# Loading the weights of the last expert pairs in 4 MB units, with one empty ring place behind the projection

## The chip, the cores and the metric

One core of one Trainium2 chip runs the kernel. The metric is the device time in microseconds; before the change it was 1182.44 us, the median of 3 runs (1182.34 to 1183.41).

## The reference

256 tokens of width 1024 go through a mixer, then a mixture of 32 experts with 4 for each token, then a gated embedding and a norm. The change acts in the expert part.

```
def moe_block(hn, w_router, b_router, w_gate_up, b_gate_up, w_down, b_down):
    ...
    def expert_block(args):
        xb, e = args
        gu = xb @ w_gate_up[e] + b_gate_up[e]
        glu = jnp.minimum(gu[:, ::2], SWIGLU_LIMIT)
        lin = jnp.clip(gu[:, 1::2], -SWIGLU_LIMIT, SWIGLU_LIMIT)
        act = glu * jax.nn.sigmoid(SWIGLU_ALPHA * glu) * (lin + 1.0)
        return act @ w_down[e] + b_down[e]
    ...
h = h + moe_block(rms_norm(h, ffn_norm[i]), ...)
ple_gate = jax.nn.sigmoid(rms_norm(h, ple_norm[i]) @ w_ple_gate[i])
h = h + ple_gate * (p[i] @ w_ple_proj[i])
return rms_norm(h, final_norm)
```

All is float32. w_gate_up has 8 MB for each expert, w_down 4 MB.

## The kernel before

The experts are taken in 16 pairs; each expert of a pair has 64 token slots, in one half of TensorE's columns. For each pair TensorE gathers its tokens by a one-hot product, runs gate/up, adds the previous pair's result to the output (the scatter), transposes the activation and runs down. The weights stream through a ring of ten 2 MB places (16 KB for each partition) on one DMA queue; a load waits until the unit ten places before it has been used. A wide pair takes its weights in units of 4 MB that fill two places, a narrow one in units of 2 MB. Gate/up is wide in pairs 5 to 12, down in pairs 5 to 11; the rows of a wide load lie otherwise over the partitions, so that the gather and the transposes take other columns. Between gate/up and down of pair 12 a unit of one place brings the weights and the input of the embedding's projection, which TensorE runs after down of that pair.

Of the kernel before, what the change touches and what calls it, by code (L numbers as in the profile page):

```python
# [47 lines left out]
GU = 2 * FF // CHUNK  # L48
DN = D // CHUNK
ROWS = 2  # L50
RING = 10
GU_STEPS = 4
DN_STEPS = 2
SLOTS = 64
PAIRS = E // 2
# [100 lines left out]

PROJ_PAIR = 12
WIDE_FROM = 5
def wide(p, kind="gu"):

    return WIDE_FROM <= p <= PROJ_PAIR if kind == "gu" else WIDE_FROM <= p < PROJ_PAIR


def rows_per(p):
# [3 lines left out]
def gu_steps(p):  # L168
    return GU_STEPS // 2 if wide(p) else GU_STEPS


def dn_steps(p):
    return DN_STEPS // 2 if wide(p, "dn") else DN_STEPS


STREAM = []
for _p in range(PAIRS):
    for _s in range(gu_steps(_p)):
        for _h in range(2):
            STREAM += [("gu", _p, _s, _h)] + [None] * wide(_p, "gu")  # L180
    if _p == PROJ_PAIR:
        STREAM.append(("proj", _p, 0, 0))
    for _s in range(dn_steps(_p)):
        for _h in range(2):
            STREAM += [("dn", _p, _s, _h)] + [None] * wide(_p, "dn")
OUTSIDE = ("gu", 0, 2, 1)
STREAM.remove(OUTSIDE)
PLACE = {unit: u for u, unit in enumerate(STREAM) if unit}
# [38 lines left out]
def build(nc, a, out):  # L227
    ctx = ExitStack()
    with ctx:
        def sem(name):  # L230
            return ctx.enter_context(nc.semaphore(name))

        def sb(name, cols, dt=F32):
            return ctx.enter_context(nc.sbuf_tensor(name, [P, cols], dt))
# [4 lines left out]
        slot = [sb(f"slot{n}", 8 * 1024) for n in range(4)]  # L239
# [15 lines left out]
        def halves(s):  # L255

            return [s[:, 4096 * n:4096 * (n + 1)].rearrange("p (k n) -> p k n", k=KT) for n in range(2)]

        job_gu = halves(slot[2]) + halves(slot[3])
        job_dn = halves(down_slot)  # L260
        ring = [t[:, 4096 * n:4096 * (n + 1)] for t in slot + [down_slot] for n in range(2)]
        ring = ring[-1:] + ring[:-1]
        two_slots = [t[:, :] for t in slot + [down_slot]]

        def slot_of(kind, p, step=0, half=0):
            at = PLACE[kind, p, step, half] % RING
            assert (kind, p, step, half) != OUTSIDE
            return two_slots[(at - 1) % RING // 2] if kind != "proj" and wide(p, kind) else ring[at]

        h = h_t[:, :].rearrange("p (t n) -> p t n", t=TT)  # L270
        xnT = xnT_t[:, :].rearrange("p (k n) -> p k n", k=KT)
# [94 lines left out]
        proj = gates_t[:, 2048:4096].rearrange("p (t n) -> p t n", t=TT)  # L366
        xg = gates_t[:, 0:1024].rearrange("p (k s) -> p k s", k=KT)
        actT = gates_t[:, 1024:2048].rearrange("p (k s) -> p k s", k=FT)
        act = fr_t[:, 0:1024]
# [74 lines left out]
        clipped, act_made = sem("glu_clipped"), sem("act_made")  # L444
# [75 lines left out]
        def _(sp):  # L520
# [30 lines left out]
            def load_unit(u):  # L551

                kind, p, step, half = STREAM[u]
                e = 2 * p + half
                if wide(p, kind):
                    rows_of = gu_wide[e][:, step] if kind == "gu" else dn_wide[e][:, step]
                else:
                    rows_of = gu_runs[e][:, step] if kind == "gu" else dn_runs[e][:, step]
                sp.dma_start(slot_of(kind, p, step, half), rows_of).then_inc(ld_unit[u % RING], 16)
# [4 lines left out]
            def half_of(u):  # L564
                return STREAM[u][3]

            def load_half(u, s):

                c = slice(2048 * s, 2048 * (s + 1))
                sp.dma_start(ring[u % RING][:, c], rows_of_unit(*STREAM[u])[:, c]).then_inc(ld_unit[u % RING], 16)  # L570
# [42 lines left out]
            for u in range(RING, N_UNITS):  # L613
                if STREAM[u] is None:
                    continue
                kind, p, step, half = STREAM[u]
                if p == PAIRS - 1 and (kind, step) in FINE:
                    if half == 0:
                        for v in (u, u + 1):
                            ring_used(sp, v - RING)  # L620
                        for s in range(2):
                            for v in (u, u + 1):
                                load_fine(v, s)
                    continue
                if u in SPLIT:
                    if half_of(u - RING) == 0:
                        sp.wait_ge(half_used, HALF.index(STREAM[u - RING][0:3]) + 1)
                        for v in (u, u + 1):
                            load_half(v, 0)
                        for v in (u, u + 1):  # L630
                            ring_used(sp, v - RING)
                            load_half(v, 1)
                    continue
                ring_used(sp, u - RING)
                if kind != "proj" and wide(p, kind):
                    ring_used(sp, u + 1 - RING)
                if kind == "proj":
                    load_projection()
                else:
                    load_unit(u)  # L640
# [644 lines left out]
        def _(pe):  # L1285
# [265 lines left out]
            def comb_transpose(b, done):  # L1551
                for t in range(TT):
                    last = nc.tensor.transpose(b[:, tok(t)], comb[:, t], ident)  # L1553
                last.then_inc(done, 1)
# [78 lines left out]

            def act_transposes(p, n):

                pe.wait_ge(act_made, GU * (p + 1) if wide(p, "dn") else GU * p + 2 * (n + 1))
                for j in range(4):
                    columns = act[:, 4 * n + j::8] if wide(p, "dn") else act[:, 512 * n + j:512 * (n + 1):4]
                    last = nc.tensor.transpose(bank[4 + n][:, j * P:(j + 1) * P], columns, ident)
                last.then_inc(at_done, 1)  # L1640

            def p_transposes():

                pe.wait_ge(ld_tail["p"], 16)
                for k in range(2):
                    for t in range(TT):
                        last = nc.tensor.transpose(bank[4][:, k * T + t * P:k * T + (t + 1) * P], prow[:, t, k * P:(k + 1) * P], ident)
                last.then_inc(p_transposed, 1)
# [8 lines left out]
            def down_wide(p):  # L1657

                ring_landed(pe, "dn", p, 0)
                for q in range(2):  # L1660
                    pe.wait_ge(at_saved, 2 * p + q + 1)
                    if q:
                        pe.wait_ge(comb_made, p + 1)
                        comb_transpose(bank[5], ct_done)
                    ks = range(4 * q, 4 * q + 4)
                    for k, n in [(k, n) for n in range(DN) for k in ks] if q else [(k, n) for k in ks for n in range(DN)]:
                        for half, c in enumerate(AB):
                            last = mm(bank[6 + n][c, :], actT[:, k, c],  # L1668
                                      slot_of("dn", p, 0, half)[:, D * k + CHUNK * n:D * k + CHUNK * (n + 1)],
                                      start=(k == 0), stop=(k == FT - 1), skip_group_check=True)  # L1670
                        if k == FT - 1:
                            last.then_inc(dn_done, 1)
# [72 lines left out]
            for p in range(PAIRS):  # L1745
                gate_up_pair(p)
                if p == 1:
                    add_rows()
                if p:
                    scatter_pair(p - 1)  # L1750
                else:
                    pe.wait_ge(wt_saved, 1)
                    pe.wait_ge(hot_made, 2)
                    gather(gather_done, (0, 1), by_rows)
                act_transposes(p, 0)
                act_transposes(p, 1)
                if p == PAIRS - 1:
                    pe.wait_ge(jobs_made, 1)
                    n_jobs = pe.value_load(jobs_i[0:1, MAX_JOBS:MAX_JOBS + 1], min_val=0, max_val=MAX_JOBS)
                if wide(p, "dn"):  # L1760
                    down_wide(p)
                else:
                    down_pair(p)
                if p == PROJ_PAIR:
                    pe.wait_ge(ld_tail["ple_proj"], 16)
                    pe.wait_ge(pT_saved, 1)
                    pe.wait_ge(ct_saved, p + 1)
                    for n in range(4):
                        if n >= 2:
                            pe.wait_ge(y_saved, DN * p + n - 1)  # L1770
                        projection(n)
                    pe.wait_ge(proj_act, 2)
                if 0 < p < PAIRS - 1:
                    pe.wait_ge(hot_made, p + 2)
                    pe.wait_ge(ct_saved, p + 1)
                    gather(gather_done, (4, 5), by_wide_rows if wide(p + 1) else by_rows)
# [85 lines left out]
```

## Time and profile before

| | before |
|---|---|
| median of 3 runs | 1182.44 us |
| the profiled execution's own time | 1184.09 us |
| its span | 1182.3 us |
| TensorE (PE) busy | 1162.3 us, 98% |
| VectorE, ScalarE busy | 276.6 us, 111.9 us |
| weights' queue (q1) | 441.99 MB, 89.0% of 16 engines' span |
| mean granted clock | 0.997 |
| chain that ended last | PE 86%, DMA 9%, SP queue 3% |

The span is the part of the profiled execution between its first and last recorded work. Busy time is the union of an engine's instructions; L1594 is line 1594 of the kernel. The page cuts the span into 40 equal slices, 29.6 us each. L1526 is the gather, L1534 the bias, L1594 gate/up, L1565 the scatter, L1639 the transposes of the activation, L1668 a wide down and L1697 a narrow one, L1653 the projection.

### The profile page before, as it was taken

How to read it: one execution, taken by the hardware profiler on the slowest of the kernel's cores; microseconds unless marked ns; L12 is line 12 of the kernel's file. 1: busy time of each engine (PE TensorE's matmuls, PEld its weight loads, DVE VectorE, ACT ScalarE, POOL GpSimd, SP SyncE). 2: the span in 40 equal slices, each digit the busy share in tenths (PEclk: the TensorE clock that was granted, in tenths of full speed). 3: DMA queues.
4: the chain of work that ended last, by engine and by line, in shares of the span. 5: the costliest groups of instructions: out<-in, count | busy, mean ns of one | idle time of the engine just before them, and what ended most of it. 6: DMA issues, size and time to landing. Idle time of an engine off the chain costs nothing.

```text
span 1182.3 us, 12287 instructions
## 1 busy us (share of the span) xinstructions
PE 1162.3 (98%) x5338; PEld 572.2 (48%) x5338; DVE 276.6 (23%) x735; ACT 111.9 (9%) x237; POOL 1.4 (0%) x8
## 2 busy tenths in 40 slices
PE   9999999999999999999999999999999999999997
PEld 8868886733343333343444444444434344434344
DVE  3124302333312121212121212121212111312114
ACT  1124410200000000000000000000000010000022
POOL 0000000000000000000000000000000000000000
PEclk9999999999999999999999999999999999999999
DMA  9833349399999999999999999999999999999971
GB/s 345 327 143 143 143 187 386 150 427 402 427 429 420 427 427 429 432 431 432 430 431 431 433 427 433 433 428 432 433 428 431 423 426 421 427 427 427 416 313 37
DMA packets 39800, 443.10 MB, mean 375 GB/s; under 512 B 5032, under 2 KB 9792, under 8 KB 19264
## 3 DMA queue, kind: packets, MB, share of 16 engines
q1 hardware_dynamic: 39408, 441.99, 89.0%
q8 instruction: 44, 0.72, 0.2%
q10 hardware_dynamic: 304, 0.28, 0.1%
q14 instruction: 12, 0.10, 0.0%
q0 software_dynamic: 32, 0.01, 0.0%
HBM read 441.22 MB, written 1.05 MB: 374 GB/s over the span
## 4 chain that ended last, share of the span: by engine, by line
PE 86%; DMA 9%; SPq 3%; ACT 1%; DVE 0%; issue 0%; POOL 0%; DVEq 0%; POOLq 0%
PE bank L1594 31%; PE bank L1307 11%; PE bank L1697 9%; PE bank L1668 8%; PE bank L1526 7%; DMA slot<-in_w_down 5%; PE bank L1565 4%; PE bank L1534 3%; SPq L583 3%; PE bank L1810 2%; PE bank L1450 2%; DMA down_slot<-in_w_gate_up 2%; DMA down_slot<-in_w_down 2%; PE bank L1315 1%; ACT gates L686 1%; PE bank L1341 1%
## 5 line engine op out<-in xcount | busy, mean ns | idle before, releaser
L1594 PE MATMUL bank<-slot,gates 128*64 128x512 f32 x1648 | 430.3, 595 | 1.4 <-DMA slot<-in_w_gate_up 0.9
L1594 PEld LDWEIGHTS bank<-slot,gates 128*64 128x64 f32 x1648 | 134.7, 137 | 241.7 <-issue 230.8
L1594 PE MATMUL bank<-down_slot,gates 128*64 128x512 f32 x384 | 148.8, 594 | 0.3 <-DMA slot<-in_w_gate_up 0.3
L1697 PE MATMUL bank<-slot,gates 128*64 128x512 f32 x464 | 113.6, 595 | 2.4 <-ACT gates L686 2.4
L1092 DVE TENSOR_SCALAR xnT<-bank 128x256 f32<-128x256 f32 x64 | 27.2, 425 | 357.9 <-PE bank L1594 357.6
L1668 PE MATMUL bank<-slot,gates 128*64 128x512 f32 x320 | 99.1, 595 | 3.2 <-ACT gates L686 1.4
L796 ACT ACTIVATE xnT<-xnT 128x256 f32<-128x256 f32 x64 | 26.6, 416 | 777.6 <-DVE xnT L1092 777.6
L1526 PEld LDWEIGHTS bank<-xnT,h 128*128 128x128 f32 x480 | 87.3, 267 | 11.8 <-issue 11.8
L1526 PE MATMUL bank<-xnT,h 128*128 128x128 f32 x480 | 90.0, 346 | 0.0
L1307 PE MATMUL bank<-xnT,slot 128*128 128x256 f32 x384 | 83.5, 379 | 0.0
L1307 PEld LDWEIGHTS bank<-xnT,slot 128*128 128x128 f32 x384 | 72.8, 190 | 10.3 <-issue 0.5
L1594 PEld LDWEIGHTS bank<-down_slot,gates 128*64 128x64 f32 x384 | 44.9, 137 | 60.8 <-issue 58.3
L1697 PEld LDWEIGHTS bank<-slot,gates 128*64 128x64 f32 x464 | 38.0, 137 | 61.5 <-issue 61.5
L1565 PE MATMUL bank<-branches,small 128*128 128x512 f32 x128 | 59.4, 604 | 0.0
L1668 PE MATMUL bank<-down_slot,gates 128*64 128x512 f32 x128 | 56.6, 595 | 1.2 <-DMA slot<-in_w_down 0.9
L1668 PEld LDWEIGHTS bank<-slot,gates 128*64 128x64 f32 x320 | 31.4, 137 | 42.8 <-issue 42.8
L1534 PE MATMUL bank<-b_gate_up,xnT 32*64 32x512 f32 x256 | 50.4, 617 | 0.9 <-DVE branches L1142 0.9
L1139 DVE COPY small<-bank 128x256 f32<-128x256 f32 x16 | 6.8, 425 | 168.4 <-PE bank L1553 168.4
L1142 DVE COPY branches<-bank 128x512 f32<-128x512 f32 x32 | 22.1, 691 | 95.5 <-PE bank L1697 54.2
L1565 PEld LDWEIGHTS bank<-branches,small 128*128 128x128 f32 x128 | 22.9, 190 | 34.7 <-issue 34.2
L1167 DVE TENSOR_TENSOR gates<-bank,small 128x512 f32<-128x512 f32 x32 | 22.1, 692 | 70.1 <-PE bank L1526 66.6
L1697 PE MATMUL bank<-down_slot,gates 128*64 128x512 f32 x112 | 35.6, 595 | 0.6 <-DMA slot<-in_w_down 0.3
(227 smaller groups left out, 739.1 us busy)
## 6 DMA issues: line engine op xcount, KB each, us to landing
slot<-in_w_gate_up SPq DMA_DIRECT2D x26, 4096.0 KB, 27.9
slot<-in_w_gate_up SPq DMA_DIRECT2D x44, 2048.0 KB, 16.9
slot<-in_w_down SPq DMA_DIRECT2D x25, 2048.0 KB, 22.1
slot<-in_w_down SPq DMA_DIRECT2D x10, 4096.0 KB, 25.9
down_slot<-in_w_gate_up SPq DMA_DIRECT2D x12, 2048.0 KB, 25.2
down_slot<-in_w_gate_up SPq DMA_DIRECT2D x6, 4096.0 KB, 25.7
down_slot<-in_w_down SPq DMA_DIRECT2D x4, 4096.0 KB, 25.9
slot<-in_w_gate_up SPq DMA_DIRECT2D x14, 1024.0 KB, 26.2
```

The costliest lines, as they stand in the source:

```text
L583: sp.dma_start(to, rows_of).then_inc(ld_fine[kind, step][s], 16)
L796: nc.scalar.activation(ex[n % 2], glu[n % 2], ACT.Sigmoid, scale=ALPHA).then_inc(sig_done, 1)
L1092: v.tensor_scalar(glu[b], psum[:, 0:CHUNK:2], LIMIT, None, ALU.min).then_inc(clip_sem, 1)
L1307: last = mm(b[:, n * T:(n + 1) * T], w[:, k, c:c + P], src[:, k], start=(k == 0), stop=(k == tiles - 1))
L1450: last = mm(b[:, 0:c1 - c0], gates[:, k, tok(t)], W[3][:, k, c0:c1], start=(k == 0), stop=(k == KT - 1))
L1526: last = mm(bank[banks[n]][:, i * P:(i + 1) * P], h[:, t, columns(4 * n + i)], hot[:, t], start=(t == 0), stop=(t == TT - 1))
L1534: mm(b[c, :], ind[c32, c], bgu[c32, :], start=True, stop=False, skip_group_check=True)
L1565: return mm(bank[n][:, :], combT[:, tok(n // 2)], Y[:, 512 * (n % 2):512 * (n % 2 + 1)], start=False, stop=False, skip_group_check=True)
L1594: last = mm(bank[4 + n][c, :], xg[:, r * m + j, c], w[:, CHUNK * n:CHUNK * (n + 1)], start=False, stop=(m == steps - 1 and j == r - 1), sk ...
L1668: last = mm(bank[6 + n][c, :], actT[:, k, c], slot_of("dn", p, 0, half)[:, D * k + CHUNK * n:D * k + CHUNK * (n + 1)], start=(k == 0), sto ...
L1697: last = mm(bank[6 + n][c, :], actT[:, 4 * q + j, c], slot_of("dn", p, q, half)[:, D * j + CHUNK * n:D * j + CHUNK * (n + 1)], start=(q == ...
L1810: last = mm(gate_bank[n][:, 0:c1 - c0], hn3T[:, k, tok(t)], w_gate[k // 4][:, k % 4, c0:c1], start=(k == 0), stop=(k == KT - 1))
```

## The change

The pairs 5 to 14 are now wide in gate/up and in down. The projection's unit is followed by an empty place, which keeps the wide units on even boundaries of the ring. The transposes of the projection's input are called from the wide down as well. The buffers of the tail follow their units to other slots, and the loop for overfull experts, which makes no pass with these inputs, names slot 0 in place of slot 2.

```diff
-def wide(p, kind="gu"):
+def wide(p):
 
-    return WIDE_FROM <= p <= PROJ_PAIR if kind == "gu" else WIDE_FROM <= p < PROJ_PAIR
+    return WIDE_FROM <= p < PAIRS - 1
...
 def dn_steps(p):
-    return DN_STEPS // 2 if wide(p, "dn") else DN_STEPS
+    return DN_STEPS // 2 if wide(p) else DN_STEPS
...
-            STREAM += [("gu", _p, _s, _h)] + [None] * wide(_p, "gu")
+            STREAM += [("gu", _p, _s, _h)] + [None] * wide(_p)
     if _p == PROJ_PAIR:
-        STREAM.append(("proj", _p, 0, 0))
+        STREAM += [("proj", _p, 0, 0), None]
     for _s in range(dn_steps(_p)):
         for _h in range(2):
-            STREAM += [("dn", _p, _s, _h)] + [None] * wide(_p, "dn")
+            STREAM += [("dn", _p, _s, _h)] + [None] * wide(_p)
...
-        job_gu = halves(slot[2]) + halves(slot[3])
+        job_gu = halves(slot[0]) + halves(slot[3])
...
             def act_transposes(p, n):
 
-                pe.wait_ge(act_made, GU * (p + 1) if wide(p, "dn") else GU * p + 2 * (n + 1))
+                pe.wait_ge(act_made, GU * (p + 1) if wide(p) else GU * p + 2 * (n + 1))
...
                     if q:
                         pe.wait_ge(comb_made, p + 1)
                         comb_transpose(bank[5], ct_done)
+                        if p == PROJ_PAIR:
+                            p_transposes()
...
-                if wide(p, "dn"):
+                if wide(p):
                     down_wide(p)
                 else:
                     down_pair(p)
```

The other lines of the diff replace wide(p, kind) by wide(p) in the same sense.

## Rows read from the trace of the kernel before

**Rows 1.** Timeline of PE, pair 12: start us, us, line, tiles, count [idle before].

```profile
911.08 7.73 PE L1526 MATMUL bank<-xnT,h 128*128 128x128 f32 x32
...
936.47 0.61 PE L1594 MATMUL bank<-slot,gates 128*64 128x512 f32 x1 [0.44 <-DMA down_slot<-in_w_gate_up]
...
955.30 7.09 PE L1697 MATMUL bank<-slot,gates 128*64 128x512 f32 x32 [0.30 <-ACT gates L686]
...
977.11 3.92 PE L1526 MATMUL bank<-xnT,h 128*128 128x128 f32 x32
```

**Rows 2.** Windows: stretch, us, busy by engine (x instructions), PEclk, DMA share, GB/s.

```profile
1100.00:1120.00 20.00, 19.07 (x90) 6.23 (x88) 2.81 (x8) 0.83 (x2) 0.00 (x0) 1.00 1.02 413
1120.00:1140.00 20.00, 19.40 (x84) 7.53 (x82) 4.10 (x11) 1.92 (x4) 0.00 (x0) 1.00 1.02 428
1140.00:1160.00 20.00, 20.00 (x62) 9.29 (x59) 7.84 (x21) 6.24 (x15) 0.00 (x0) 1.00 0.25 103
```

**Rows 3.** The page: GB/s moved, in 40 slices of the span.

```profile
GB/s 345 327 143 143 143 187 386 150 427 402 427 429 420 427 427 429 432 431 432 430 431 431 433 427 433 433 428 432 433 428 431 423 426 421 427 427 427 416 313 37
```

More of the change, by code:

```diff
@@ L267, in slot_of @@
             assert (kind, p, step, half) != OUTSIDE
-            return two_slots[(at - 1) % RING // 2] if kind != "proj" and wide(p, kind) else ring[at]
+            return two_slots[(at - 1) % RING // 2] if kind != "proj" and wide(p) else ring[at]
         h = h_t[:, :].rearrange("p (t n) -> p t n", t=TT)
@@ L554, in load_unit @@
                 e = 2 * p + half
-                if wide(p, kind):
+                if wide(p):
                     rows_of = gu_wide[e][:, step] if kind == "gu" else dn_wide[e][:, step]
@@ L634, in _ @@
                 ring_used(sp, u - RING)
-                if kind != "proj" and wide(p, kind):
+                if kind != "proj" and wide(p):
                     ring_used(sp, u + 1 - RING)
@@ L1634, in act_transposes @@
             def act_transposes(p, n):
-                pe.wait_ge(act_made, GU * (p + 1) if wide(p, "dn") else GU * p + 2 * (n + 1))
+                pe.wait_ge(act_made, GU * (p + 1) if wide(p) else GU * p + 2 * (n + 1))
                 for j in range(4):
-                    columns = act[:, 4 * n + j::8] if wide(p, "dn") else act[:, 512 * n + j:512 * (n + 1):4]
+                    columns = act[:, 4 * n + j::8] if wide(p) else act[:, 512 * n + j:512 * (n + 1):4]
                     last = nc.tensor.transpose(bank[4 + n][:, j * P:(j + 1) * P], columns, ident)
@@ L1759, in _ @@
                     n_jobs = pe.value_load(jobs_i[0:1, MAX_JOBS:MAX_JOBS + 1], min_val=0, max_val=MAX_JOBS)
-                if wide(p, "dn"):
+                if wide(p):
                     down_wide(p)
```

## The prediction

> From pair 5 on TensorE and the DMA engines are both almost full. In the 20 us stretches of pair 15 the queues hold the engines at 1.02 and TensorE is busy 19.07 and 19.40 us, so it idles only 1.5 us there [rows 2]. A pair needs 24 MB of weights, about 58.5 us at 430 GB/s [rows 3].
>
> The change does three things on that path. First, a wide pair is not only a load format: its gather of h reads columns with another stride. The 32 products took 7.73 us ahead of wide pair 12 and 3.92 us ahead of narrow pair 13 [rows 1]. Pairs 13 and 14 now pay the former: 2 x 3.8 = 7.6 us more for TensorE.
>
> Second, down of pair 12 starts on the whole 8 MB instead of on the first 4 MB. The last gate/up unit of pair 12 landed at 936.4 us; 1.3 MB for the projection and 8.4 MB for down at about 425 GB/s [rows 3] put the landing near 959.2. The narrow down began at 955.3 [rows 1]: 3.9 us of new wait, before any gain. Down of 13 and 14 will have landed by then, since the longer gathers make TensorE later.
>
> Third, the longer runs: slices of wide pairs move about 431 GB/s, those of narrow ones about 426 [rows 3], 1.5 us over 59 MB. The empty place makes gate/up of pair 13 wait for the projection's end, an estimated 4 to 5 us gap in the loads. Neither shows in the end, as TensorE then comes after the data.
>
> The end moves by 7.6 + 3.9, less the 1.5 us of waits that vanish in pair 15: about +9.7 us, so 1192.1 us.
>
> The strongest way to a time that is not slower: the loads, not TensorE, set the end, the dearer gathers fall into waits for data, and the better rate alone counts, giving 1181.0 us.
>
> I predict 1192.1 us, in a range of 1187.5 to 1195.0, with chances of 0.03 for faster, 0.03 for within 0.2% and 0.94 for slower.

## The result, and the profile after

The change makes the kernel slower.

| | before | after |
|---|---|---|
| median of 5 runs each, on the same chip | 1183.41 us (1182.34 to 1184.02) | 1195.92 us (1193.39 to 1196.91) |
| ratio of after to before | | 1.0101, 95% interval 1.009 to 1.0112 |
| the profiled execution's own time | 1184.09 us | 1193.39 us |
| its span | 1182.3 us | 1191.5 us |
| PE busy | 1162.3 us | 1168.2 us |

The profiled execution is the fastest of the five. The traces explain 9.2 us of span; the medians differ by 12.5 us. Both executions have an equal tail of 40.8 us behind the last down product (1182.3 less 1141.53, 1191.5 less 1150.73).

The first view is the timeline of PE from pair 12 to pair 15 after the change (start us, us, engine, line, tiles, count, and in brackets the idle time before). The line numbers are 2 higher from down on: L1670 is a wide down, L1699 a narrow one. It answers to [rows 1].

```profile
909.72 7.73 PE L1526 MATMUL bank<-xnT,h 128*128 128x128 f32 x32
...
957.21 8.51 PE L1670 MATMUL bank<-slot,gates 128*64 128x512 f32 x32 [4.27 <-DMA slot<-in_w_down]
...
973.47 7.13 PE L1653 MATMUL bank<-slot 128*128 128x512 f32 x16
980.44 7.50 PE L1526 MATMUL bank<-xnT,h 128*128 128x128 f32 x32
...
1081.99 0.61 PE L1670 MATMUL bank<-slot,gates 128*64 128x512 f32 x1 [0.67 <-DMA down_slot<-in_w_down]
1096.40 4.04 PE L1526 MATMUL bank<-xnT,h 128*128 128x128 f32 x32
```

Down of pair 12 now waits 4.27 us for its units, and the 32 products behind the wait take 8.51 us in place of 7.09. The gather for pair 13 takes 7.50 us in place of 3.92. Down of pair 14 waits 0.67 us for its units; before the change it began at 1071.12, behind a wait of 0.29 us for ScalarE:

```profile
1071.12 7.09 PE L1697 MATMUL bank<-slot,gates 128*64 128x512 f32 x32 [0.29 <-ACT gates L686]
```

The chain of waits (which piece of work was waited for, in order of time) shows how down of pair 12 comes late after the change: its load is issued at 934.71 and lands 22 us later.

```profile
934.71 0.34 SPq L559
935.05 0.04 issue
935.09 22.03 DMA slot<-in_w_down
957.12 0.09 issue
957.21 8.51 PE bank L1670 x32
```

At the start of the gather for pair 12 this execution is 1.4 us earlier than the one before the change. It was 1.7 us earlier at 340 us already, ahead of the first pair that the change could touch. Most of that arises at 230 to 235 us, where the granted clock was 0.66 in the profiled execution before and 1.00 in the one after:

```profile
230.00:235.00 5.00, 5.00 (x34) 3.47 (x24) 1.45 (x5) 1.34 (x2) 0.00 (x0) 0.66 1.01 426
...
230.00:235.00 5.00, 5.00 (x42) 2.90 (x32) 2.88 (x11) 1.22 (x1) 0.00 (x0) 1.00 1.00 423
```

From the gather for pair 12 on, the difference adds up so:

| stretch | before | after | difference |
|---|---|---|---|
| gather for pair 12 to down of 12 | 911.08 to 955.30 | 909.72 to 957.21 | +3.3 |
| first 32 products of that down | 7.09 | 8.51 | +1.4 |
| gather for pair 13, in the chain of waits | 3.76 | 7.34 | +3.6 |
| gather for pair 14 to down of 14 | 1031.33 to 1071.12 | 1038.21 to 1081.99 | +4.0 |
| down of 14 to the end of down of 15 | 1071.12 to 1141.53 | 1081.99 to 1150.73 | -1.7 |
| sum, and less the earlier start | | | +10.6, +9.2 |

The windows view shows the granted clock and the loads (stretch, its us, busy by engine and instructions, PEclk, DMA share, GB/s). Two of its lines answer to [rows 2], the page's line below to [rows 3].

```profile
920.00:940.00 20.00, 20.00 (x92) 6.50 (x92) 1.18 (x3) 0.42 (x1) 0.00 (x0) 1.00 0.92 378
...
955.00:960.00 5.00, 2.79 (x8) 1.07 (x10) 0.00 (x0) 0.00 (x0) 0.00 (x0) 0.67 0.99 426
960.00:965.00 5.00, 5.00 (x25) 1.77 (x24) 0.00 (x0) 0.00 (x0) 0.00 (x0) 0.99 1.00 429
...
975.00:980.00 5.00, 5.00 (x13) 2.15 (x12) 0.69 (x1) 1.20 (x2) 0.00 (x0) 1.00 0.02 7
...
1100.00:1120.00 20.00, 20.00 (x96) 6.17 (x97) 1.58 (x5) 0.00 (x0) 0.00 (x0) 1.00 1.01 412
1120.00:1140.00 20.00, 19.70 (x88) 7.76 (x86) 6.33 (x16) 2.76 (x6) 0.00 (x0) 1.00 1.02 422
```

```profile
GB/s 346 321 142 142 142 206 362 176 428 419 428 422 428 428 427 427 436 431 430 434 426 435 427 433 430 434 428 432 430 433 427 396 335 435 426 436 418 416 266 36
```

The clock was at 0.67 in the stretch of 955 to 960 us, in which the wait ends and down begins. The queues stood still at 975 to 980 us (share 0.02) and were at 0.92 at 920 to 940. The causes of both are in the waits of SP, which issues the loads (what was waited for: us in total, times, longest):

```profile
SPq L559 <- PE bank L1653: 31.4, 1, 31.4
```

and in its timeline:

```profile
934.71 0.82 SPq L559 DMA_DIRECT2D slot<-in_w_down  x2
948.46 0.33 SPq L559 DMA_DIRECT2D slot<-in_w_gate_up  x1
948.83 0.43 SPq L559 DMA_DIRECT2D down_slot<-in_w_gate_up  x1
980.64 0.81 SPq L559 DMA_DIRECT2D slot<-in_w_gate_up  x2
```

Gate/up of pair 13 waits 31.4 us for L1653, the projection, whose place it fills; its loads are issued at 980.64, when the queue has run dry. Down of pair 12 now lies on the places that gate/up of the same pair gives back at 934.7, ten places on.

### The profile page after: what moved, and what is told of

Read it like the earlier page. It is cut to its first block, busy times and chain, and to the rows that moved or that the text cites. A ratio compares the mean times of both kernels' runs of the same rounds, so it can differ in the third digit from the quotient of the medians.

```text
span 1191.5 us, 12263 instructions
## 1 busy us (share of the span) xinstructions
PE 1168.2 (98%) x5338; PEld 578.3 (49%) x5338; DVE 276.6 (23%) x735; ACT 112.1 (9%) x237; POOL 1.4 (0%) x8
## 4 chain that ended last, share of the span: by engine, by line
PE 88%; DMA 10%; ACT 1%; DVE 0%; issue 0%; SPq 0%; DVEq 0%
PE bank L1594 31%; PE bank L1670 12%; PE bank L1307 11%; PE bank L1526 8%; PE bank L1699 7%; DMA slot<-in_w_down 7%; PE bank L1534 4%; DMA down_slot<-in_w_down 3%; PE bank L1565 3%; PE bank L1812 2%; PE bank L1450 2%; PE bank L1315 1%; PE bank L1341 1%; PE bank L1363 1%; PE bank L1653 1%; PE bank L1362 1%
## 5 line engine op out<-in xcount | busy, mean ns | idle before, releaser
L1670 PE MATMUL bank<-slot,gates 128*64 128x512 f32 x480 | 143.0, 601 | 8.9 <-DMA slot<-in_w_down 6.6
L1594 PE MATMUL bank<-down_slot,gates 128*64 128x512 f32 x368 | 141.8, 594 | 0.0
L1526 PEld LDWEIGHTS bank<-xnT,h 128*128 128x128 f32 x480 | 94.7, 284 | 11.7 <-issue 11.6
L1526 PE MATMUL bank<-xnT,h 128*128 128x128 f32 x480 | 97.3, 361 | 0.0
L1670 PEld LDWEIGHTS bank<-slot,gates 128*64 128x64 f32 x480 | 45.6, 138 | 73.5 <-issue 73.5
L1670 PE MATMUL bank<-down_slot,gates 128*64 128x512 f32 x160 | 70.7, 595 | 1.0 <-ACT gates L686 1.0
L1699 PE MATMUL bank<-slot,gates 128*64 128x512 f32 x288 | 63.8, 595 | 1.2 <-ACT gates L686 1.2
L1699 PEld LDWEIGHTS bank<-slot,gates 128*64 128x64 f32 x288 | 21.7, 137 | 37.0 <-issue 37.0
L686 ACT ACTIVATE gates<-bank 128x512 f32<-128x512 f32 (+2 forms) x49 | 26.9, 586 | 74.3 <-PE bank L1639 54.9
```

Of the source, the lines that this page charges most:

```text
L686: return nc.scalar.activation(o, i, ACT.Copy, scale=scale)
L1526: last = mm(bank[banks[n]][:, i * P:(i + 1) * P], h[:, t, columns(4 * n + i)], hot[:, t], start=(t == 0), stop=(t == TT - 1))
L1594: last = mm(bank[4 + n][c, :], xg[:, r * m + j, c], w[:, CHUNK * n:CHUNK * (n + 1)], start=False, stop=(m == steps - 1 and j == r - 1), sk ...
L1670: last = mm(bank[6 + n][c, :], actT[:, k, c], slot_of("dn", p, 0, half)[:, D * k + CHUNK * n:D * k + CHUNK * (n + 1)], start=(k == 0), sto ...
L1699: last = mm(bank[6 + n][c, :], actT[:, 4 * q + j, c], slot_of("dn", p, q, half)[:, D * j + CHUNK * n:D * j + CHUNK * (n + 1)], start=(q == ...
```

## The experiments

All ratios are to the kernel before on the same chip. The changed kernel had 1.0101.

### Narrow gathers for pairs 13 and 14

```diff
-gather(gather_done, (4, 5), by_wide_rows if wide(p + 1) else by_rows)
+gather(gather_done, (4, 5), by_wide_rows if wide(p + 1) and p + 1 <= PROJ_PAIR else by_rows)
```

> The changed kernel with one thing undone: the gathers for pairs 13 and 14 read h at the columns of a narrow pair, so that these two pairs compute on tokens' features in the wrong order; the loads are unchanged. Theory P (TensorE's own path sets the end): the two gathers give back 3.4 + 3.7 us and the time falls from 1195.9 by about 7 to 1188.8 us. Theory L (the gap in the loads while they wait for the projection, 5 us in the stretch 975 to 980 us, sets the end): nothing is gained, 1195.9 us. Theory B (both paths end within 1 us of each other, since TensorE waits only 0.67 us for down of pair 14): at most 0.7 us is gained, 1195.2 us, and the 7 us turn up as a wait for down of pair 14, which may cost granted clock besides.

Measured: 1196.78 us, ratio 1.0111 (1.0094 to 1.0127): nothing gained. Its waits of PE for data, from 880 us on:

```profile
PE bank L1594 <- DMA slot<-in_w_gate_up: 4.4, 2, 2.2
PE bank L1670 <- DMA slot<-in_w_down: 4.2, 1, 4.2
```

and its timeline:

```profile
982.51 3.92 PE L1526 MATMUL bank<-xnT,h 128*128 128x128 f32 x32
...
1005.85 15.65 PE L1594 MATMUL bank<-slot,gates 128*64 128x512 f32 x64 [2.20 <-DMA slot<-in_w_gate_up]
...
1064.20 15.65 PE L1594 MATMUL bank<-slot,gates 128*64 128x512 f32 x64 [2.20 <-DMA slot<-in_w_gate_up]
```

The 7 us saved came back as two waits of 2.20 us for gate/up units (not, as theory B had put it, at down of pair 14), and as clock: the 64 products behind each took 15.65 us, where they take 13.95 elsewhere. 4.4 + 3.4 = 7.8 us. Theory P falls.

### The projection's place given free early

```diff
-pT = px(2 * T).rearrange("p (k n) -> p k n", k=2)
+pT = gates_t[:, 3584:4096].rearrange("p (k n) -> p k n", k=2)
+wpp_read = h_t[:, 0:2 * D].rearrange("p (k n) -> p k n", k=2)
+prow_read = h_t[:, 0:TT * PLE].rearrange("p (t n) -> p t n", t=TT)
...
-eng.wait_ge(proj_done, 4)
+eng.wait_ge(ld_tail["ple_proj"], 16)
+eng.wait_ge(ld_tail["p"], 16)
```

The products read wpp_read in place of wpp, the transposes prow_read in place of prow.

> The changed kernel without the gap in the loads: the projection's products and the transposes ahead of them read h in place of the projection's weights and input, which are still loaded, so that the place is given free when they have landed and not when the projection is done; the products' values are left out, their count and shape are not. Theory P: no change, 1195.9 us. Theory L: the 5 us gap at 975 to 980 us goes and the time falls by about 6 to 1190 us. Theory B: down of pair 14 lands earlier, but TensorE comes 0.67 us later than that at best, so 1195.2 us.

Measured: 1194.94 us, ratio 1.0099 (1.0079 to 1.0119): the same as the changed kernel. Its windows show the standstill gone:

```profile
960.00:980.00 20.00, 20.00 (x81) 7.73 (x78) 2.50 (x4) 1.79 (x3) 0.00 (x0) 0.99 0.99 425
980.00:1000.00 20.00, 20.00 (x90) 10.96 (x90) 3.86 (x11) 0.00 (x0) 0.00 (x0) 1.00 1.01 433
```

Theory L falls too: with the dear gathers TensorE comes no earlier, and down of pair 14 begins at 1081.88 in place of 1081.99.

### Both together

> The changed kernel with both of the edits above: the projection's place given free when its data have landed, and narrow columns in the gathers for pairs 13 and 14. Theory P: as the narrow gathers alone, about 1188.8 us. Theory L: as the early release alone, about 1190 us. Theory B: only both together pay; the 7.1 us of the gathers are gained down to where the loads land without the gap, so about 1189.5 us while each alone stays at 1195.2 us.

Measured: 1190.13 us, ratio 1.005 (1.0034 to 1.0067), that is 6.0 us less by the ratios (0.0051 x 1184) where each alone gives none. Theory B holds. The wait ahead of down of pair 12 is still there:

```profile
958.92 9.39 PE L1673 MATMUL bank<-slot,gates 128*64 128x512 f32 x32 [4.49 <-DMA slot<-in_w_down]
```

This time the 32 products behind it took 9.39 us, 2.3 us more than 7.09.

### Down of pair 12 narrow again

```diff
-def wide(p):
+def wide(p, kind="gu"):
...
-    return WIDE_FROM <= p < PAIRS - 1
+    return WIDE_FROM <= p < PAIRS - 1 and (kind, p) != ("dn", PROJ_PAIR)
```

The calls for down name their kind again, as in the kernel before.

> The changed kernel with one thing undone: down of pair 12 again in 2 MB units with 16 KB runs, behind the same empty place. All theories: the 4.27 us wait ahead of down of pair 12 is gone, and with it the fall of the granted clock to 0.67 behind it. The projection ends about 4.7 us earlier (3.3 us by the wait, 1.4 us by the clock: the 32 products behind it took 8.51 us in place of 7.09), the gap in the loads shrinks by as much, and the time falls to about 1191.2 us. If the fall of the clock costs more than 1.4 us in the usual execution, by more than that, to 1189 us.

Measured: 1190.61 us, ratio 1.0055 (1.0038 to 1.0071), 5.4 us less than the changed kernel by the ratios. Its windows at 940 to 980 us:

```profile
940.00:960.00 20.00, 19.70 (x90) 7.72 (x86) 6.47 (x17) 2.75 (x6) 0.00 (x0) 1.00 1.02 435
960.00:980.00 20.00, 20.00 (x80) 9.72 (x76) 3.19 (x5) 1.79 (x3) 0.00 (x0) 1.00 0.96 398
```

The clock stays at 1.00, and the queues are at 0.96 where they were at 0.75: the projection ends earlier and gives its place back earlier. From the gather for pair 12 to the end of the projection this trace has 65.5 us, the changed kernel's 70.8. This is the largest gain of the three parts that were undone one at a time. The empty place was still there, and so was the low rate at 934 to 937 us (share 0.46 to 0.64 in each us), but down began at 955.19 without a wait for data.

### The wait filled with work

```diff
+if p == PROJ_PAIR:
+    for _ in range(9):
+        mm(bank[6][:, :], ident, h[:, 0, 0:512], start=True, stop=True)
 ring_landed(pe, "dn", p, 0)
```

> The changed kernel with nine 128x512 products (0.44 us each, 4.0 us, their result is written over) put on TensorE between the transposes and the wait ahead of down of pair 12, where it idled 4.27 us. The loads are unchanged. If the idle time is what lets the granted clock fall to 0.67 behind it, the clock stays at 1.00, the 32 products behind the wait take 7.09 us in place of 8.51, and the time falls by 1.4 us, from a ratio to before of 1.0101 to 1.009; if the usual execution of the changed kernel, 2.5 us slower than its profiled one, loses more clock there, by up to 4 us, to 1.0067. If the 32 products are slow by the loads that land beside them or by anything else than the idle time, they keep 8.5 us and the ratio stays at 1.0101 or rises.

Measured: 1197.37 us, ratio 1.0118 (1.0101 to 1.0135). The filler came out at twice the size that was meant: its nine calls gave 18 instructions and took 7.89 us, not 4.0, and pushed down of pair 12 back. Its timeline:

```profile
954.73 7.89 PE L1661 MATMUL bank<-h,cmain 128*128 128x512 f32 x18
962.55 7.09 PE L1673 MATMUL bank<-slot,gates 128*64 128x512 f32 x32
```

and its windows:

```profile
960.00:965.00 5.00, 5.00 (x19) 1.75 (x19) 0.00 (x0) 0.00 (x0) 0.00 (x0) 1.00 1.03 446
```

Without the idle time the same 32 products took 7.09 us at clock 1.00, with the queues just as busy (share 1.03). So the idle time, not the loads beside them, slowed them. The total says nothing of the gain to be had, as the filler cost more than it kept. Its four runs lay within 0.6 us (1197.18 to 1197.77), where the changed kernel's five spread over 3.5 us; but the kernel before, which has no such wait, spread over 2.8 us in the seven runs beside it (1182.47 to 1185.31).

### All three undone

The edits of the narrow gathers, of the early release and of the narrow down of pair 12 in one kernel.

> The changed kernel with all three: down of pair 12 in 2 MB units, the projection's place given free when its data have landed (its products read h instead), and narrow columns in the gathers for pairs 13 and 14 (their tokens' features come in the wrong order). Left of the change are the 4 MB units of pairs 13 and 14 and the empty place. Theory S (the waits ahead of down of pair 12, the dear gathers and the gap in the loads are all of the loss): the time of before, 1184 us, less up to 1.5 us for the longer runs. Theory W (the loads cannot bring the whole 8 MB for down of pair 14 earlier than about 1077 to 1078 us, while before the change its first 4 MB were enough at 1071.1 us): about 6 us stay, 1189 to 1190 us, no better than with early release and narrow gathers alone, and TensorE waits some 6 to 7 us in all for units of pairs 13 and 14, with a lower clock behind the waits.

Measured: 1189.05 us, ratio 1.0043 (1.0026 to 1.0059). Theory W holds for the total, theory S falls. Its timeline:

```profile
1019.35 7.09 PE L1673 MATMUL bank<-slot,gates 128*64 128x512 f32 x32 [1.11 <-DMA slot<-in_w_down]
1033.76 4.04 PE L1529 MATMUL bank<-xnT,h 128*128 128x128 f32 x32
1058.24 15.65 PE L1597 MATMUL bank<-slot,gates 128*64 128x512 f32 x64 [3.15 <-DMA slot<-in_w_gate_up]
1078.74 0.61 PE L1673 MATMUL bank<-slot,gates 128*64 128x512 f32 x1 [0.34 <-ACT gates L689]
```

TensorE waits for whole units: 0.27 us at gate/up of 13, 1.11 at down of 13 and 3.15 at gate/up of 14, with 1.7 us of clock behind the last. Down of pair 14, which theory W had named, waits no more; it begins at 1078.74, as late as forecast, since the wait came one unit earlier. The gate/up units of pair 14 that are waited for were issued only when down of pair 13 had given its places back, and landed 24 us later:

```profile
1033.87 24.24 DMA slot<-in_w_gate_up
```

The parts do not add up: down of pair 12 narrow alone gave 5.4 us, gathers and early release together 6.0, all three 6.9 by the ratios.

## Why the prediction was wrong in size and right in direction

The forecast was 1192.1 us, 9.7 us above the 1182.44 us of before, in a range to 1195.0; measured were 1195.92 us, 12.5 us above the 1183.41 us of before in the same runs, so 1.0 us of the miss lies in the starting point and 2.8 us in the sum. (Its three terms, 7.6 + 3.9 less 1.5, make 10.0 and not the 9.7 that was written, so the terms themselves miss by 2.5.)

The kernel is slower mainly because TensorE and the loads have hardly any slack toward each other in pairs 12 to 14, and 4 MB units use up more than there is. Down of pair 12 waits 4.3 us for its whole 8 MB and loses clock behind the wait; with that down alone put back to 2 MB units the kernel took 1190.61 us, 5.4 us less by the ratios to before. Behind it two paths end together, TensorE's with two dearer gathers, and the loads' with a standstill of 5 us. Either one removed alone gained nothing (ratios 1.0111 and 1.0099 beside 1.0101), both removed gained 6.0 us (1.005). Even so the gains do not add up: with down of pair 12, the gathers and the standstill all undone the kernel still took 1189.05 us, 6.9 us less than the changed kernel and 5 us more than before, as TensorE then waits for the 4 MB units of pairs 13 and 14.

**The dearer gathers**, forecast at 2 x 3.8 us: right in the trace, 3.6 and 3.7 us in the chain of waits. That they are a price of 7 us by themselves was wrong. With narrow columns in both (which leaves out the right order of the features, and changes no load) the kernel took 1196.78 us; TensorE came earlier, waited 2.2 us twice for gate/up units, and lost 1.7 us of clock behind each wait. The weight loads of a gather take 328 ns each in a wide pair and 196 ns in a narrow one, where h is read at every fourth float and at every second. The Trainium skill, in "SBUF — State Buffer", section "Door 1: The DMA port swizzle", tells of 16-byte lines, of which at least two accesses are needed for full bandwidth; every second float has two accesses in a line and every fourth has one, and the two durations agree with that. The same note gives 4 floats as how far one can stride for free; here every fourth float cost 328 ns against 196, and the measurement decides. No run here varied the stride alone beyond these two.

**The new wait of down of pair 12**, forecast at 3.9 us from a landing at 959.2: the trace has a wait of 4.27 us, and down begins 3.3 us later than before, counted from the gather for pair 12. That term was right in size, in part by luck. The forecast let the queue run on without a break from the last gate/up unit; in the trace the load of down could only be issued at 934.71, when the first half of gate/up of pair 12 had given its places back, after about 1.6 us in which the queue ran low (share 0.92 of 20 us), and it took 22.0 us. The wait itself comes from the size of the unit: with down of pair 12 in 2 MB units, behind the same empty place and the same late issue, it began without a wait for data. What the empty place adds to the wait was not measured; the 1.6 us are the estimate from this trace.

**The clock behind that wait** is the step that failed: the sum, "7.6 + 3.9, less the 1.5 us of waits that vanish", has no term for it. In the profiled execution the granted clock is 0.67 in the 5 us stretch in which the wait ends, a mix of the levels of 2.4 and 1.2 GHz, and the first 32 products take 8.51 us in place of 7.09: 1.4 us. The other traces that have this wait show 8.44, 8.41 and 9.39 us for the same products, so it costs from 1.3 to 2.3 us. With TensorE kept at work through the wait they took 7.09 us at clock 1.00. The Trainium skill, in "TensorE: Matmul & The Clock Gate", Part 1, says that the throttled state is the default and that activity releases it; the trace agrees, with 1.00 at 950 to 955 us, ahead of most of the idle time, and 0.67 at 955 to 960.

The term brings the three terms' 10.0 us to 11.4 us at 1.4 us of clock, and to 12.3 at 2.3; 12.5 were measured between the medians. The profiled execution, the fastest of the five, has 10.6 us from the gather for pair 12 on: 7.3 for the gathers, 3.3 for the wait, 1.4 for the clock, 0.3 for down of pair 14, less 1.7 in pair 15. This execution was also spared a loss that has nothing to do with the change: at 230 to 235 us the granted clock was 1.00 in it and 0.66 in the profiled execution before. Of the eight profiled executions of this case five have that loss (clock 0.66 to 0.74) and three have not, and it puts them 1.3 to 2.5 us apart at 340 us (338.3 to 338.7 against 340.0 to 340.8). So two losses of clock differ from one execution to the next, that one and the one behind the wait of down of pair 12. How much of each is in the median execution is not shown, as it has no trace; its mean clock is 0.996 beside 0.997. So the last 1 to 2 us of the median stay open.

**The landing of down of 13 and 14**, said to be early enough: down of 13 did not wait for data, down of 14 waited 0.67 us. Small, but it marks the second path.

**The gap in the loads**, said to be 4 to 5 us and not to show in the end: nearly right in size (share 0.75 at 960 to 980 us and 0.95 at 980 to 1000, some 6 us of the queues' time) and right that it costs nothing here: with the projection's place given free as soon as its data have landed (the products then read other values, equal in count and shape) the kernel took 1194.94 us, the same time within its interval. What the forecast missed is that the gap leaves no slack at all, so that the cost of the gathers cannot be bought back without it. A second gap came unforeseen, of about 1.6 us at 920 to 940 us (share 0.92 of 20 us): with the empty place, down of pair 12 lies on places that are given back only at 934.7.

**The waits that vanish in pair 15**, forecast at 1.5 us: 1.7 us, but not the same ones. The waits for loads of 0.93 and 0.30 us went, with some 0.2 us at each restart; the wait of 0.29 us for ScalarE ahead of down of pair 15, which the forecast had counted in, stayed.

**What remains with the three causes undone**: 1189.05 us, ratio 1.0043, still 5 us slower than before. TensorE waits there 4.5 us for whole units of pairs 13 and 14 and loses 1.7 us of clock behind the longest. The units behind the longest wait, of 3.15 us, were issued only when down of pair 13 had given its places back. The narrow units before the change let TensorE begin on the first 4 MB of each 8. No run separates the empty place from the 4 MB units of pairs 13 and 14, so what each has of the 5 us stays open. The rival in the forecast, that the loads set the end and the better rate of longer runs alone would count, falls too: with the whole change the queues moved 435, 429 and 435 GB/s in the three 20 us stretches from 1000 to 1060 us against 426, 428 and 428 before, about 1.3% better, and none of it reached the end.

## What to carry to other kernels

Where an engine and the loads are both full, ask of a larger load unit when its last byte lands and when its first place comes free, not how fast it moves: here the rate rose by about 1% and the time by 1.0%. Price a new wait of TensorE with the clock behind it. And read both paths to the end: a cost removed from one of two paths that end together shows as nothing, so an experiment that removes one alone does not tell that it is small. Before setting a trace against a median, look whether the two profiled executions had the same clock in the part that the change leaves alone.

## What the runs showed of the hardware that was not expected

- Short idle times of TensorE can cost clock. Behind 2.20 us of idle time 64 products took 15.65 us in place of 13.95 (twice in one run), behind 3.15 us also 15.65. Behind 4.1 to 4.5 us the next 32 products took 8.41 to 9.39 us in place of 7.09. Behind the waits of 0.3 to 1.1 us in pairs 12 to 14, 32 products took 7.09 us and 64 took 13.95.
- The same idle time does not always cost the same. Behind 1.15 us of it at 228 us, the same work ahead of the first pair took about 1.5 us longer in the trace before the change (clock 0.50 at 232 to 234 us) than in the one after it (1.00). Behind the wait of down of pair 12 the traces of four kernels show 1.3, 1.4, 1.4 and 2.3 us.
- Weight loads of 128x128 float32 took 328 ns each where every fourth float is read and 196 ns where every second is.
